# Two weight chunks split sooner, a PSUM bank of its own for attention's output, a key subtraction put inside the convolution, and two row masks moved ahead of a weight split

## What was changed

Five edits of order and one of place; the work is the same.

- The split of the fifth chunk (number 4) is put ahead of the squares that remain on ScalarE, and after the sixth square on VectorE, where it was after the eleventh and the twelfth.
- The split of the seventh chunk (number 6) is put ahead of the square roots on ScalarE and of the inverses on VectorE.
- Attention's output is accumulated in bank 7. It was in the last quarter of bank 4, whose other part takes the turned weights. The wait for the copy of the head before goes from the turning product to the value product.
- VectorE's `unit_low` of the odd unit stands after the second tap of the convolution, where it was behind the fourth.
- The low part of one output chunk (tile index 7 with a lead of 3) is made after the fourth mask of the memory group, where it was after the second.

```diff
             def value_head(h):
                 pe.wait_ge(turned_out, 2 * h + 2)
+                if h:
+                    pe.wait_ge(a_out, h)
                 for t in range(TILES):
                     n_keys = P if t < 4 else LASTP
-                    last = mm(bank[4][0:OWN, VALUED_AT:VALUED_AT + VD], aT[0:n_keys, t, :],
+                    last = mm(bank[7][0:OWN, 0:VD], aT[0:n_keys, t, :],
                               vn[0:n_keys, t, h * VD:(h + 1) * VD], start=(t == 0), stop=(t == 4))
...
                     h = s - 1
                     pe.wait_ge(weighed, h + 1)
-                    if h:
-                        pe.wait_ge(a_out, h)
-                    else:
+                    if h == 0:
                         pe.wait_ge(v_out, 2 * HA)
...
@@ VectorE
             for k in range(KC):
                 add_squares(k)
-                if k == 11:
+                if k == 5:
                     lo(4)
...
             lo(5)
+            lo(6)
             for i, (a0, a1) in enumerate(halves):
                 dve.wait_ge(rooted, i + 1)
                 V.reciprocal(rstd_b[:, a0:a1], rstd_b[:, a0:a1]).then_inc(rstd_made, 1)
...
             for t in range(2, HA):
                 first = K_AT[2 * t]
-                lo(first + LEAD)
+                if t > 2:
+                    lo(first + LEAD)
                 scale_k(t - 1)
...
                 V.tensor_copy(mixn[0:OWN, h * VD:(h + 1) * VD],
-                              bank[4][0:OWN, VALUED_AT:VALUED_AT + VD]).then_inc(a_out, 1)
+                              bank[7][0:OWN, 0:VD]).then_inc(a_out, 1)
...
                     if j < W - 1:
                         step(ins)
+                    if j == 1 and midway:
+                        midway()
...
+                odd_unit = U_UNIT + 2 * t + 1
                 if t:
-                    conv_tile(t - 1)
-                if U_UNIT + 2 * t + 1 < UNITS:
-                    unit_low(U_UNIT + 2 * t + 1)
+                    conv_tile(t - 1, midway=(lambda: unit_low(odd_unit)) if odd_unit < UNITS else None)
+                else:
+                    unit_low(odd_unit)
                 lo(U0 + 2 * t + 1 + LEAD)
...
                 if 0 < t < HM:
                     mask_scores(t)
-                if t == 1:
+                if t == 3:
                     lo(out_at[7] + LATE_LEAD)
...
@@ ScalarE
             hi(3)
-            for k in range(4, 6):
+            hi(4)
+            for k in range(4, KC):
                 square_x(k)
-            for k in range(6, KC):
-                square_x(k)
-                if k == 10:
-                    hi(4)
             hi(5)
+            hi(6)
...
             for t in range(2, HA):
                 first = K_AT[2 * t]
-                hi(first + LEAD)
+                if t > 2:
+                    hi(first + LEAD)
                 square_k(t - 2)
```

More of the change, by code:

```diff
@@ L100 @@
 OWN_P = 96
-VALUED_AT = 384
 P_GROUP = 8
@@ L1435, in scale_u, with conv_tile @@
                 V.tensor_tensor(u[:, 2 * n0 + S:UP], b1[:, split:HALF], rstd_b[:, S:T], ALU.mult).then_inc(u_out, 1)
-            def conv_tile(t):
+            def conv_tile(t, midway=None):
                 u = upad[:, t % 2, :]
```

## The computation

```python
z = rms_norm(x, norm_g) @ w_in                       # queries, keys, values, u, vm, og, gates
qa, ka = rms_norm(qa, q_g), rms_norm(ka, k_g)        # per head, 64 wide
p = softmax(qa @ ka / 8 - slope * distance)          # 8 heads x 2 maps, prompt or paged cache
a = (p[:, :, 0] - lam * p[:, :, 1]) @ va             # differential attention
conv = conv_b + sum(up[:, j:j + T] * conv_w[j] for j in range(4))
ua = silu(conv)                                      # to the mLSTM group: q, k = ua @ w_qm, ua @ w_km
s = (q @ k) * exp(d - m)                             # causal chunk, d from the gates
h = (w_inter * q @ C0 + s @ v) / max(|den|, exp(-m)) # mLSTM memory, state C, n, m written out
x = x + concat(rms_norm(a), rms_norm(h) * sigmoid(og)) @ w_out
y = x + square(relu(rms_norm(x) @ w_up)) @ w_down
```

## Baseline

| | |
|---|---|
| Time, median of 3 runs | 1118.16 us |
| Time of the profiled execution | 1109.56 us |
| Span of its slowest core (core 2) | 1107.1 us |
| TensorE products, busy | 1052.3 us (95%) |
| VectorE, busy | 763.2 us (69%) |
| ScalarE, busy | 594.4 us (54%) |
| Read from HBM | 244.53 MB, 224 GB/s over the span |
| Chain that ended last | PE 69%, DMA 17%, DVE 8%, ACT 3%, issue 2% |

### Its profile

How to read it: one execution, slowest core, us unless ns; L and a number is a source line. 1 busy time by engine, 2 the same in 40 slices (tenths; PEclk the granted TensorE clock), 3 DMA queues, 4 the chain that set the end, 5 groups by cost and what they waited for, 6 DMA issues and landing times.

```text
span 1107.1 us, 15647 instructions; the slowest of 8 cores (1099.4 to 1107.1 us)
## 1 busy us (share of the span) xinstructions
PE 1052.3 (95%) x6307; PEld 814.6 (74%) x6307; DVE 763.2 (69%) x957; ACT 594.4 (54%) x759; POOL 164.1 (15%) x163
## 2 busy tenths in 40 slices
PE   5899999999899999999999999999999999999995
PEld 5888899998669999989888656666665665555552
DVE  5677784445672897665543558868899997767774
ACT  5544433335443634545442437747788786656662
POOL 2200013442432431154300000000000000000000
PEclk9899999999899999999999899999999999999998
DMA  8345544444562434277766548999999999999993
GB/s 269 131 149 167 167 128 145 147 139 154 195 206 97 150 117 133 89 237 235 239 212 189 191 135 267 341 292 287 344 325 330 337 325 342 329 325 344 325 340 123
DMA packets 68905, 249.01 MB, mean 225 GB/s; under 512 B 8610, under 2 KB 8689, under 8 KB 68510
## 3 DMA queue, kind: packets, MB, share of 16 engines
q1 hardware_dynamic: 56882, 206.81, 57.0%
q0 software_dynamic: 11952, 41.22, 11.2%
HBM read 244.53 MB, written 3.38 MB: 224 GB/s over the span
## 4 chain that ended last, share of the span: by engine, by line
PE 69%; DMA 17%; DVE 8%; ACT 3%; issue 2%; SPq 1%; DVEq 0%; POOL 0%; ACTq 0%
PE bank L120 18%; PE bank L121 18%; PE bank L122 18%; DMA zone_a<-in_w_down 5%; DMA zone_b<-in_w_down 3%; DVE w_lo L1182 2%; DMA core_table_and_rstd_rows<-in_w_down 2%; DMA d_scores<-in_w_down 2%; DMA w_raw<-in_w_down 2%; PE bank L1091 2%; DMA mix<-in_w_down 2%; DMA zone_a<-in_x_t 1%; PE bank L924 1%; PE bank L928 1%; PE bank L1017 1%
## 5 line engine op out<-in xcount | busy, mean ns | idle before, releaser
L120 PE MATMUL bank<-x_hi,w_lo 128*128 128x266 f32 (+1 forms) x912 | 266.8, 292 | 17.3 <-DVE x_lo L1187 12.3
L121 PE MATMUL bank<-x_lo,w_hi 128*128 128x266 f32 (+1 forms) x912 | 262.8, 288 | 0.0
L122 PE MATMUL bank<-x_hi,w_hi 128*128 128x266 f32 (+1 forms) x912 | 262.5, 288 | 0.0
L1182 DVE TENSOR_TENSOR w_lo<-w_raw,w_hi 128x1024 fp32r<-128x1024 f32 x144 | 175.6, 1221 | 61.5 <-ACT w_hi L1739 60.0
L1739 ACT ACTIVATE w_hi<-w_raw 128x1024 fp32r<-128x1024 f32 x144 | 151.5, 1054 | 115.5 <-PE bank L122 98.2
L120 PEld LDWEIGHTS bank<-x_hi,w_lo 128*128 128x128 f32 (+1 forms) x912 | 171.6, 188 | 20.1 <-DVE w_lo L1182 15.9
L121 PEld LDWEIGHTS bank<-x_lo,w_hi 128*128 128x128 f32 (+1 forms) x912 | 172.3, 189 | 0.6
L122 PEld LDWEIGHTS bank<-x_hi,w_hi 128*128 128x128 f32 (+1 forms) x912 | 171.5, 188 | 0.3
L120 PE MATMUL bank<-w_hi,h_t_lo 128*68 128x512 f32 x192 | 76.9, 401 | 11.3 <-DVE w_lo L1182 10.8
L1182 DVE TENSOR_TENSOR w_lo<-zone_a,w_hi 128x1024 fp32r<-128x1024 f32 x56 | 67.6, 1222 | 19.4 <-ACT w_hi L1739 19.2
L120 PE MATMUL bank<-w_hi,x_t_lo 128*68 128x512 f32 x192 | 76.1, 396 | 0.0
(11 more groups left out here) (413 smaller groups left out, 2156.1 us busy)
## 6 DMA issues: line engine op xcount, KB each, us to landing
w_raw<-in_w_in SPq DMA_DIRECT2D x97, 512.0 KB
zone_a<-in_w_down SPq DMA_DIRECT2D x43, 512.0 KB, 18.8
zone_a<-in_w_up SPq DMA_DIRECT2D x30, 512.0 KB, 18.2
w_raw<-in_w_up SPq DMA_DIRECT2D x24, 512.0 KB
zone_b<-in_w_up SPq DMA_DIRECT2D x20, 512.0 KB, 16.4
zone_b<-in_w_down SPq DMA_DIRECT2D x20, 512.0 KB, 18.0
w_raw<-in_w_down SPq DMA_DIRECT2D x20, 512.0 KB
w_raw<-in_w_out SPq DMA_DIRECT2D x12, 512.0 KB
```

The costliest lines, as they stand in the source:

```text
L120: nc.tensor.matmul(out, llo, rhi, start=first, stop=False)
L121: nc.tensor.matmul(out, lhi, rlo, start=False, stop=False)
L122: return nc.tensor.matmul(out, lhi, rhi, start=False, stop=last)
L1182: V.tensor_tensor(low_part, place(i)[0], high.bitcast(F32), ALU.subtract).then_inc(lo_made, 1)
```

## Forecast, written ahead of the run

TensorE was taken to bound the kernel in all four places touched, and weight transfers the last 210 us. The terms 6 + 4 + 2 + 1.5 = 13.5 us, with perhaps 1 us lost, gave 1105.5 us, range 1096 to 1118 us.

## On the chip

Run time went down by 1.4%.

| | before | changed |
|---|---|---|
| Time, median of 5 runs each, on one chip | 1116.52 us | 1100.62 us |
| Ratio, with its 95% interval | | 0.9859 [0.9834, 0.9884] |
| A second comparison, on another occasion | 1111.79 us | 1096.02 us |
| Its ratio | | 0.9866 [0.9847, 0.9885] |

The kernel became faster by 1.4%, 15.9 us. That is less than 2%, but the interval is clear of 1.

What follows compares the result with a forecast made beforehand.

Steps and rivals of the forecast that it cites:

- The start: Fifth and seventh chunk splits: the early split ends a 3.4 us wait and most slow clock, the seventh's saves 1.5; 6 us counted.
- Attention: Turning product: its own bank ends 4.0 us of waits for output copies, with 3 us clock loss; 4 us of 7 counted.
- the softmax chain across VectorE and ScalarE is close behind: In attention: the softmax chain would soon hold TensorE once the copy wait ended, so only 4 us of 7 were counted.
- The odd unit's low part: Score units: making this low part earlier takes 2 us of the 3.5 us they wait for the biased scores.
- The masks: Memory group's masks: making them earlier takes 1.5 us of a 2.2 us wait.
- The end: Last 210 us: bound by weight transfers at full rate, they move up with the rest, with perhaps 1 us lost.
- The way to the other side: Transfers from about 660 us on set the end, and moved instructions only shift waits elsewhere: about 1119 us.

## Review

### Why the prediction was right in its range, and which step missed

**The outcome and its main cause.** The time fell from 1116.52 to 1100.62 us, by 15.9 us; 1105.5 us was forecast, with 1096 to 1118 as the range, and a change within 2% as the likeliest outcome. The direction, the range and that outcome held. The gain was 3.4 us larger than the forecast of 12.5 us, and the forecast started from a time before of 1118.16 us, 1.6 us above the one measured beside the changed kernel. The main cause is attention's output in a bank of its own: alone it made the kernel faster by 0.67% (1110.11 to 1102.4 us, 7.4 us by the ratio), about half of the whole. It ended waits of 4.0 us of TensorE for VectorE's copies, and on most cores, with the longest of them, 2.2 us, a stretch in which the clock was down, on core 2 to 0.52 over 5 us and 0.80 over 5 more. The core that had the waits and kept its clock took 78.0 us for the stage (from attention's first score product to its last value product), those that lost it 79.5 to 81.1 us, and without the waits it is 72.5 us. The Trainium skill, "PSUM — Partial Sum Buffer", section "PSUM bank collisions raise a hardware error", says to guard PSUM with semaphores by bank and quadrant (32 partitions), not by address; by that rule TensorE's writes and VectorE's copy, on the same partitions of bank 4, must exclude each other although their columns are disjoint. No run here tests that, as none left the wait out within one bank; what is shown is that the wait stood in the program while both shared the bank, and that 4.0 us of waiting went with it.

**The start, 6 us forecast.** The step was: the early split ends a wait of 3.4 us and most of the slow clock behind it, the seventh chunk's split 1.5 us more, and part returns. The split alone gave 0.44%, 4.9 us, and on core 2 the clock from 25 to 60 us went from 0.90 to 1.00. The mechanism and nearly the size were right, and part did return as forecast: most cores still waited about 1 us for a low part, some 0.5 to 1.0 us more for the sum of squares. The forecast came from core 2, which gained 5.4 us to attention's first product in the changed kernel; the median core gained 3.4 us, as four of the eight cores of the kernel before had kept the full clock there.

**Attention, 4 us of 7 forecast.** The mechanism was right, the size too small: the term measured 7.8 us in the stage, and 7.4 us in the time with the bank alone. The step that missed is "the softmax chain across VectorE and ScalarE is close behind". With the bank changed, 0.9 us of waits for VectorE and ScalarE were left in the stage, and they were there before. The turning product had waited for a copy that stands behind a mask addition, a maximum and a subtraction of 1.23 us in VectorE's order, not for a result of the chain. VectorE was nearly full where the longest wait had been (busy 13.89 of 15 us with the bank alone), and still TensorE did not wait for it there.

**The odd unit's low part, 2 us forecast.** This step failed. The 2 us were taken from 3.5 us of waits in which the units of paged scores waited for the biased scores, but the move shifted another instruction, the unit's own low part. The biasing stayed behind the whole convolution and a chunk's low part. With the move undone the kernel took 1094.27 us, a ratio of 0.9862 against 0.9859 and 0.9866 with it, and the waits summed to 3.9 us, with it to 4.0 us. With the biasing itself put ahead of the chunk's low part, the waits fell to 2.1 us and the stage, from attention's last value product to the last of these units, from 81.0 or 82.5 to 78.6 us on every core.

**The masks, 1.5 us forecast.** One chunk's low part, moved behind the memory group's masks, was to end part of a wait of 2.2 us. The direction was right, the size too small: 4.3 us in the stage, 4.2 us in the time with this move alone. The forecast took part of the wait and nothing of the clock. The trace of the kernel before had 0.83 over the 20 us around that wait on core 2, 3.4 us lost; with the move alone it is 1.00.

**The end, 1 us lost forecast.** The last 210 us, bound by weight transfers, were said to move up with the rest, with perhaps 1 us lost. They did move up: each part reached the end when it was made alone (7.4, 4.9 and 4.2 us, 16.5 us in sum), and the whole gave 15.7 and 14.9 us. The difference has the forecast's size, but it is smaller than the width of the intervals, so the 1 us is neither shown nor refuted. In the median of the cores the part behind the memory heads was longer than the 442.5 us of the kernel before in every other trace, by 0.5 to 5.4 us; what that comes from is open. That transfers bound this part is seen from the die with the lower clock. The window from 850 to 1060 us of the changed kernel's first trace, core 2 and then core 5, reads:

```profile
850.00:1060.00 210.00, 195.96 (x855) 114.53 (x854) 166.44 (x149) 143.31 (x147) 0.00 (x0) 0.99 1.00 333
```

```profile
850.00:1060.00 210.00, 210.00 (x885) 126.56 (x884) 179.38 (x159) 156.94 (x159) 0.00 (x0) 0.91 1.00 332
```

The DMA engines are full on both, and the lower clock takes up what was idle time of TensorE: behind the memory heads core 5 took 450.8 us against 445.4 us on core 2, 1.2% more, with a clock of 0.90 against 0.98. The way to the other side, transfers that hold the end at 1119 us, did not come.

By the ratios, attention gave 3.4 us and the masks 2.7 us more than forecast, the start 1.1 us and the unit's move 2 us less: 12.5 us of forecast become 15.5 us, against 15.7 us measured. Each of these terms has an interval of about 2 us to either side, so the closeness is partly luck.

### What to carry to other kernels

A wait of TensorE is worth more than its length where the granted clock falls behind it (4.0 us of waits and 3.4 us of clock in attention on one core, 2.2 and 3.4 us at the masks): read the clock in the windows behind the longer waits, on several cores, and count both. Where two results share a bank and one waits for the other's copy, a free bank removes the wait without faster work elsewhere. To end a wait, find by the start and end times which instruction releases it, look at what stands before that one in its engine's order, and move it; an instruction beside it that is made sooner gave nothing here (3.9 and 4.0 us of waits).

### What the runs showed of the hardware

On core 2 of the kernel before a single wait of 2.2 us in front of the turning product was followed by 5 us at a clock of 0.52 and 5 us at 0.80. Read by single microseconds the clock stood at 0.50 (1.2 GHz) from 283 to 289 us and at 1.00 behind that. The same length of wait at the masks was followed by 0.50 from 631 to 637 us, which makes 0.83 over 20 us. The Trainium skill, "TensorE: Matmul & The Clock Gate", section "What's actually happening", gives 1.2 and 2.4 GHz as the two states of the clock gate, and says that the phase of its counting differs from run to run. The traces fit that behind these waits: the values between are means over a window, and core 0 kept a clock of 1.00 behind the same wait in the same execution. One stage with the same two waits (1.9 us, and 1.6 us) took 80.6 us on some cores and 82.1 us on others of one execution, with a clock of 1.00 or 0.96 in the 45 us around them:

```profile
375.00:420.00 45.00, 41.51 (x335) 41.14 (x334) 39.50 (x75) 18.88 (x23) 12.36 (x12) 1.00 0.33 106
```

```profile
375.00:420.00 45.00, 41.55 (x323) 41.19 (x323) 38.09 (x70) 17.46 (x22) 12.07 (x10) 0.96 0.34 106
```

These are cores 2 and 3 of the kernel with the convolution's move undone. Busy time is equal, the products that started in it are 335 and 323. So one core's trace can show such a loss or not by chance. With the shorter waits of the biasing put ahead (0.49 and 1.6 us), no core of eight showed it. The length of a wait alone did not decide it either: at the start of the kernel before core 1 waited 3.1 us and had 1.00 from 25 to 60 us, core 3 waited 1.8 us and had 0.95, and in the changed kernel's second trace core 1 had 0.95 behind waits of only 0.8 and 1.0 us.

Not every value between the two levels is a mean over them. On the die with the lower clock in the changed kernel's first trace, core 6 stood at 0.81 in every stretch of 2 us from 26 to 42 us, with TensorE busy throughout and no wait:

```profile
26.00:42.00 16.00, 16.00 (x120) 16.00 (x119) 13.06 (x19) 13.26 (x20) 8.71 (x9) 0.81 0.71 235
```

Core 7 stood at 0.81 there too, while cores 4 and 5 of the same die had 1.00. What set this level was not tried.
